# The down product of three MLP chunks as seven block products per weight slab, with GpSimd making the sums

### What is the reference?

```python
D_FF = 4 * D_MODEL
...
def first_block(x, ...):
...
        x = x + merged @ w_out[l]
        h2 = rms_norm(x, norm_mlp[l])
        x = x + jnp.square(jax.nn.relu(h2 @ w_up[l])) @ w_down[l]
    return rms_norm(x, norm_final)
...
def reference(...):
    x = first_block(...)
    return second_block(...)
```

### What does the change do?

In the first three of the four chunks the product of a `w_down` slab with the squares is taken as a 2x2 block product: the slab's rows are split into even and odd blocks of 128 and its 256 columns into two halves; the squares are split the same way by feature block, and by the two halves of the tokens. Seven block products replace eight. Each is 4 row blocks by 3 passes, 12 matmuls of 128x256, so a slab has 84 matmuls of 128x256 in place of 48 of 128x512. GpSimd makes four sums of state blocks (128x256) for each pair of hidden tiles, 16 a chunk, and four sums of weight blocks (128x512) for each slab. ScalarE and VectorE split the seven weight operands of a slab ("units", 128x512 each) one by one where they split a whole slab (128x2048) before, and VectorE adds seven results to `x`, one after the other. Some results share a bank with an earlier one and accumulate in it. The last chunk is as before. The loops over chunks are unrolled on all engines but the one that issues transfers.

```diff
@@ -75,12 +75,23 @@
 WARM = 11
 J_L, JL = 57, 28
 G_X, G_IN, G_A, G_B, G_MERGE, G_OUT, G_MLP = 0, 8, 26, 34, 42, 74, 82
-G_L, GL = 146, 108
+G_L, GL = 122, 108
 F_X, F_IN, F_MERGE, F_OUT, F_MLP = 0, 8, 26, 58, 66
-F_L, FL = 130, 100
+F_L, FL = 106, 100
+FAST = CHUNKS - 1
+G_TAIL, F_TAIL = G_MLP + FAST * KT, F_MLP + FAST * KT
+PRODUCTS = 7
+B11, T1, B21, B22, T2, T3, T4, B12 = range(8)
+OPERAND = (B11, T1, T2, B21, T3, B22, T4)
+HOME = ("x", "z", "x", "y", "x", "z", "x")
+LANDS = ((0, 0), (1, 1), (0, 1), (0, 0), (1, 1), (0, 1), (1, 0))
+COMBINED = {1: 0, 2: 1, 4: 2, 5: 3}
+PLAIN = {0: (0, 0), 3: (1, 0), 6: (1, 1)}
+REUSED = (-8, -10, -2, -14, -2, -4, -2)
+PREPARED = ((), (4,), (), (5,), (6,), (7, 8), (9, 10), (11, 12), (13, 14))
 G_LAST = G_L + (LAYERS - 1) * GL + 100
-H_IN, H_MERGE, H_MLP, H_L, HL = 0, 18, 26, 58, 32
+H_IN, H_MERGE, H_MLP, H_L, HL = 0, 18, 26, 34, 32
...
+    K.hc = at("hc", 16, [P, 2, HALF, PRODUCTS, SEQ // 2], F32R)
+    K.stage = at("stage", 0, [P, 2, 8, SEQ // 2], F32)
+    K.comb = at("comb", 72, [P, 4, SEQ], F32)
...
+def down_slab(c, s):
+    return J_MLP + 8 * c + 4 + s
+def product_bank(K, n):
+    home, odd = HOME[n % PRODUCTS], n // PRODUCTS % 2
+    return {"x": (K.G[2], K.G[1]), "y": (K.G[0], K.T[1]), "z": (K.G[3], K.T[0])}[home][odd][:, 0:SEQ // 2]
+def unit(K, n, part):
+    i = n % PRODUCTS
+    return K.w[:, 1 - i // 4, part, i % 4 * SEQ:(i % 4 + 1) * SEQ].rearrange("p (k c) -> p k c", k=HALF)
+def slab_part(K, j, odd, m):
+    return K.raw[:, j % 2, :].rearrange("p (k e m c) -> p k e m c", k=HALF, e=2, m=2)[:, :, odd, m, :]
+def unit_source(K, n):
+    j, i = down_slab(0, 0) + n // PRODUCTS % 4, n % PRODUCTS
+    if i in COMBINED:
+        return K.comb[:, COMBINED[i], :].rearrange("p (k c) -> p k c", k=HALF)
+    return slab_part(K, j, *PLAIN[i])
...
+    def state_combined(c, i):
+        b, n = K.stage[:, i % 2, :, :], 4 * HALF * c + 4 * i
+        pool.wait_ge(K.h_sq, KT * c + 2 * i + 1)
+        nc.gpsimd.tensor_tensor(b[:, T1, :], b[:, B12, :], b[:, B11, :], ALU.subtract).then_inc(K.h_comb, 1)
+        pool.wait_ge(K.h_sq, KT * c + 2 * i + 2)
+        pool.wait_ge(K.h_comb, n + 1)
+        nc.gpsimd.tensor_tensor(b[:, T2, :], b[:, B22, :], b[:, T1, :], ALU.subtract).then_inc(K.h_comb, 1)
+        nc.gpsimd.tensor_tensor(b[:, T3, :], b[:, B22, :], b[:, B12, :], ALU.subtract).then_inc(K.h_comb, 1)
+        pool.wait_ge(K.h_comb, n + 2)
+        nc.gpsimd.tensor_tensor(b[:, T4, :], b[:, B21, :], b[:, T2, :], ALU.subtract).then_inc(K.h_comb, 1)
+    def weights_combined(c, s):
+        j, n, m = down_slab(c, s), 4 * (4 * c + s), (PRODUCTS - 1) * (4 * c + s - 1)
+        a11, a12, a21, a22 = [slab_part(K, j, odd, f) for f in range(2) for odd in range(2)]
+        s1, s2, s3, s4 = [K.comb[:, i, :].rearrange("p (k c) -> p k c", k=HALF) for i in range(4)]
+        pool.wait_ge(K.w_in_sem[j % 2], j // 2 * 64)
+        if m >= 0:
+            pool.wait_ge(K.unit_lo, m + 2)
+        nc.gpsimd.tensor_tensor(s1, a21, a22, ALU.add).then_inc(K.w_comb, 1)
+        if m >= 0:
+            pool.wait_ge(K.unit_lo, m + 3)
+        pool.wait_ge(K.w_comb, n + 1)
+        nc.gpsimd.tensor_tensor(s2, s1, a11, ALU.subtract).then_inc(K.w_comb, 1)
+        if m >= 0:
+            pool.wait_ge(K.unit_lo, m + 5)
+        nc.gpsimd.tensor_tensor(s3, a11, a21, ALU.subtract).then_inc(K.w_comb, 1)
+        if m >= 0:
+            pool.wait_ge(K.unit_lo, m + 6)
+        pool.wait_ge(K.w_comb, n + 2)
+        nc.gpsimd.tensor_tensor(s4, a12, s2, ALU.subtract).then_inc(K.w_comb, 1)
+    for c in range(FAST):
+        state_combined(c, 0)
+        state_combined(c, 1)
+        weights_combined(c, 0)
+        state_combined(c, 2)
+        state_combined(c, 3)
+        for s in range(1, 4):
+            weights_combined(c, s)
...
+    def state_hi(c, i, first, end, combined):
+        if combined:
+            act.wait_ge(K.h_comb, 4 * HALF * c + 4 * i + combined)
+        else:
+            act.wait_ge(K.h_sq, KT * c + 2 * i + 2)
+        if c:
+            act.wait_ge(K.prod, 4 * PRODUCTS * c)
+        nc.scalar.activation(K.hc[:, 0, i, first:end, :], K.stage[:, i % 2, first:end, :], ACT.Copy).then_inc(K.h_hi, 1)
+    def state_hi_rest(c, i):
+        state_hi(c, i, B21, T2, 0)
+        state_hi(c, i, T2, T3, 2)
+        state_hi(c, i, T3, B12, 4)
+    def unit_hi(c, n):
+        s, i = divmod(n, PRODUCTS)
+        if s:
+            act.wait_ge(K.prod, PRODUCTS * (4 * c + s - 1) + i + 1)
+        elif i in (0, 4):
+            act.wait_ge(K.tile_full, F_MLP + KT * c + (6 if i == 0 else KT))
+        if i == 0:
+            act.wait_ge(K.w_in_sem[down_slab(c, s) % 2], down_slab(c, s) // 2 * 64)
+        if i in COMBINED:
+            act.wait_ge(K.w_comb, 4 * (4 * c + s) + COMBINED[i] + 1)
+        nc.scalar.activation(unit(K, n, 0), unit_source(K, n), ACT.Copy).then_inc(K.w_hi if i == PRODUCTS - 1 else K.unit_hi, 1)
+    def fast_chunk(c):
+        j, f = J_MLP + 8 * c, F_MLP + KT * c
+        for i in range(4):
+            if i == 0 and c:
+                act.wait_ge(K.prod, 4 * PRODUCTS * c)
+            if i < 3:
+                split(Num(j + i + 1), Num(f + 2 * i))
+            else:
+                for n in range(4):
+                    unit_hi(c, n)
+            for k in range(2 * i, 2 * i + 2):
+                act.wait_ge(K.tile_out, G_MLP + KT * c + k + 1)
+                if k % 2 == 0 and 4 * c + i >= 2:
+                    act.wait_ge(K.h_lo, 4 * (4 * c + i - 1))
+                dst = K.stage[:, i % 2, B21:T2, :] if k % 2 else K.stage[:, i % 2, ::B12, :]
+                nc.scalar.activation(dst, K.t[:, k % 3, :].rearrange("p (h c) -> p h c", h=2),
+                                     ACT.Square).then_inc(K.h_sq, 1)
+                if k % 2 == 0:
+                    if i:
+                        state_hi_rest(c, i - 1)
+                    state_hi(c, i, B11, B21, 1)
+        state_hi(c, 3, B21, T2, 0)
+        state_hi(c, 3, T2, T3, 2)
+        unit_hi(c, 4)
+        state_hi(c, 3, T3, B12, 4)
+        for n in range(5, 4 * PRODUCTS):
+            unit_hi(c, n)
+        act.wait_ge(K.prod, PRODUCTS * (4 * c + 3) + 4)
+        split(Num(j + 8), Num(0))
+    for c in range(FAST):
+        fast_chunk(c)
...
+    def state_lo(c, i, first, end, done):
+        dve.wait_ge(K.h_hi, 4 * (HALF * c + i) + done)
+        nc.vector.tensor_tensor(K.hc[:, 1, i, first:end, :], K.stage[:, i % 2, first:end, :],
+                                K.hc[:, 0, i, first:end, :].bitcast(F32), ALU.subtract).then_inc(K.h_lo, 1)
+    def state_lo_rest(c, i):
+        state_lo(c, i, B21, T2, 2)
+        state_lo(c, i, T2, T3, 3)
+        state_lo(c, i, T3, B12, 4)
+    def unit_lo(c, n):
+        s, i = divmod(n, PRODUCTS)
+        if i == PRODUCTS - 1:
+            dve.wait_ge(K.w_hi, down_slab(c, s) + 1 + QA_MORE)
+        else:
+            dve.wait_ge(K.unit_hi, (PRODUCTS - 1) * (4 * c + s) + i + 1)
+        nc.vector.tensor_tensor(unit(K, n, 1), unit_source(K, n), unit(K, n, 0).bitcast(F32),
+                                ALU.subtract).then_inc(K.w_lo if i == PRODUCTS - 1 else K.unit_lo, 1)
+    def product_in(c, n):
+        s, i = divmod(n, PRODUCTS)
+        m, half = LANDS[i]
+        dve.wait_ge(K.prod, 4 * PRODUCTS * c + n + 1)
+        earlier = [e for e in range(i) if LANDS[e] == LANDS[i]]
+        if earlier:
+            dve.wait_ge(K.prod_in, 4 * PRODUCTS * c + n - i + earlier[-1] + 1)
+        x = K.x[:, 2 * s + m, half * SEQ // 2:(half + 1) * SEQ // 2]
+        nc.vector.tensor_tensor(x, product_bank(K, n), x, ALU.add).then_inc(K.prod_in, 1)
+    def fast_chunk(c):
+        j = J_MLP + 8 * c
+        for i in range(4):
+            for k in range(2 * i, 2 * i + 2):
+                if KT * c + k >= 3:
+                    dve.wait_ge(K.h_sq, KT * c + k - 2)
+                rectified(k, Num(G_MLP + KT * c + k), Num(F_MLP + KT * c + k))
+                if k % 2 == 0:
+                    if i:
+                        state_lo_rest(c, i - 1)
+                    state_lo(c, i, B11, B21, 1)
+            if i < 2:
+                split(Num(j + i + 2))
+            if i == 2:
+                for n in range(4):
+                    unit_lo(c, n)
+        product_in(c, 0)
+        state_lo(c, 3, B21, T2, 2)
+        state_lo(c, 3, T2, T3, 3)
+        for n in range(1, 4 * PRODUCTS):
+            if n == 2:
+                state_lo(c, 3, T3, B12, 4)
+            product_in(c, n)
+            for m in PREPARED[n] if n < len(PREPARED) else (n + 6,):
+                if m < 4 * PRODUCTS:
+                    unit_lo(c, m)
+            if n == 4 * PRODUCTS - 3:
+                split(Num(j + 8))
+        split(Num(j + 9))
...
-        eight(Num(J_MLP, (c, 8)), Num(G_MLP, (c, 16)), gx, **first)
-        eight(Num(J_MLP + 4, (c, 8)), Num(G_MLP + 8, (c, 16)), big, split_ready(Num(H_MLP, (c, 8))))
-
-    chunk(0, ready=norm_ready(Num(KT)), norm=(Num(1), Num(S_N2)))
-    with pe.Fori(1, CHUNKS) as c:
-        chunk(c)
```

(122 more changed lines are left out.)

### What did one profiled run look like?

The page is one execution under the profiler, slowest core; times in us unless marked ns, Lnnn a source line. Parts: engine busy times, 40 slices in busy tenths (PEclk is TensorE's granted clock), DMA queues, the critical chain, the costliest instruction groups (busy, mean ns, idle before and its releaser), DMA issues.

```text
span 1453.4 us, 18730 instructions
## 1 busy us (share of the span) xinstructions
PE 1440.3 (99%) x7061; PEld 1204.6 (83%) x7061; DVE 783.5 (54%) x1306; ACT 611.2 (42%) x960; POOL 358.9 (25%) x361
## 2 busy tenths in 40 slices
PE   9999999999999999999999999999999999999999
PEld 7888888888888888888888888888888888888887
DVE  5648864444443434334478795444446879543432
ACT  5436862234332323233434695343333469533221
POOL 3004521011000000000406785121120678510000
PEclk9999999999999999999999999999999999999999
DMA  5564332323322322322232124223323202322232
GB/s 197 83 127 118 105 109 91 112 87 100 107 95 87 110 92 87 115 87 87 73 117 64 30 60 115 88 87 94 110 73 111 71 30 59 112 92 87 87 103 71
DMA packets 161952, 135.60 MB, mean 93 GB/s; under 512 B 35848, under 2 KB 153872, under 8 KB 161872
## 3 DMA queue, kind: packets, MB, share of 16 engines
q1 hardware_dynamic: 161712, 134.47, 31.1%
q10 hardware_dynamic: 160, 0.07, 0.0%
HBM read 124.23 MB, written 2.92 MB: 87 GB/s over the span
## 4 chain that ended last, share of the span: by engine, by line
PE 93%; DVE 3%; ACT 1%; POOL 1%; issue 1%; DVEq 0%; ACTq 0%; POOLq 0%
PE G L1995 72%; PE G L1977 3%; PE G L2419 3%; PE S L1977 3%; PE T L2086 3%; PE G L2110 2%; PE G L2117 2%; PE G L2207 1%; DVE sq L1572 1%; POOL t L875 1%; PE G L2383 1%; PE G L2161 1%; PE G L2043 1%; ACT w L1076 1%; POOL z L971 0%
## 5 line engine op out<-in xcount | busy, mean ns | idle before, releaser
L1995 PE MATMUL G<-gx,w 128*128 128x512 f32 x2928 | 672.3, 390 | 1.3 <-DVE w L1435 1.3
L1995 PEld LDWEIGHTS G<-gx,w 128*128 128x128 f32 x2928 | 548.6, 188 | 116.8 <-DVE w L1435 2.0
L1435 DVE TENSOR_TENSOR w<-raw,w 128x2048 fp32r<-128x2048 f32 (+3 forms) x109 | 247.9, 2274 | 226.0 <-ACT w L1076 225.8
L1076 ACT ACTIVATE w<-raw 128x2048 fp32r<-128x2048 f32 (+2 forms) x111 | 206.0, 1855 | 142.4 <-PE G L1995 109.6
L1995 PE MATMUL G<-kvb,w 128*128 128x512 f32 x960 | 218.4, 389 | 0.0
L1995 PEld LDWEIGHTS G<-kvb,w 128*128 128x128 f32 x960 | 180.2, 188 | 37.4
L875 POOL TENSOR_TENSOR t<-t,rden 128x512 f32<-128x512 f32 (+2 forms) x128 | 108.9, 852 | 112.9 <-DVE rden L1578 110.9
L917 POOL TENSOR_TENSOR t<-sig 128x512 f32<-128x512 f32 x24 | 35.4, 1473 | 338.1 <-DVE sig L1646 338.1
L1015 POOL TENSOR_TENSOR sumsq_f<-sumsq_f,sq_f 128x512 f32<-128x512 f32 x7 | 9.1, 1300 | 333.4 <-ACT sq_f L1106 333.4
L1709 DVE TENSOR_TENSOR x<-G,x 128x512 f32<-128x512 f32 x48 | 33.1, 689 | 103.2 <-PE G L1995 103.2
L1138 ACT ACTIVATE t<-sq,nm 128x512 f32<-128x512 f32 (+3 forms) x128 | 80.1, 626 | 16.9 <-DVE nm L1572 16.4
(11 more groups left out here) (257 smaller groups left out, 1862.0 us busy)
## 6 DMA issues: line engine op xcount, KB each, us to landing
raw<-in_w_in SPq DMA_DIRECT2D x98, 512.0 KB, 7.6
raw<-in_w_up SPq DMA_DIRECT2D x32, 512.0 KB
raw<-in_w_down SPq DMA_DIRECT2D x32, 512.0 KB
raw<-in_w_out SPq DMA_DIRECT2D x24, 512.0 KB
raw<-in_w_attn_proj SPq DMA_DIRECT2D x8, 512.0 KB
raw<-in_w_fourier_proj SPq DMA_DIRECT2D x8, 512.0 KB
biasb<-bias_rows SPq DMA_DIRECT2D x24, 128.0 KB
xin<-in_x SPq DMA_DIRECT2D x4, 512.0 KB, 6.9
```

The source lines that it names most:

```text
L1076: nc.scalar.activation(high, cut(K.raw[:, j % 2, 0:n]), ACT.Copy).then_inc(K.w_hi, 1)
L1435: nc.vector.tensor_tensor(low, cut(K.raw[:, s, 0:n]), high.bitcast(F32), ALU.subtract).then_inc(K.w_lo, 1)
L1995: mm = nc.tensor.matmul(b[:, :], w(p, k), x(q, k), start=(k == i == 0), stop=(k == kts - 1 and i == len(PASSES) - 1))
```

### How fast was the old version?

| What | Value |
|---|---|
| Time, median of 3 | 1455.36 us (1453.21 to 1455.53) |
| The profiled execution's own time | 1455.19 us |
| Its span | 1453.4 us |
| TensorE matmul (PE) busy | 1440.3 us, 99% |
| TensorE weight load (PEld) busy | 1204.6 us, 83% |
| VectorE (DVE) busy | 783.5 us, 54% |
| ScalarE (ACT) busy | 611.2 us, 42% |
| GpSimd (POOL) busy | 358.9 us, 25% |
| Share of PE in the chain that ended last | 93% |
| Granted clock, mean over the span | 0.999 |

### Faster or slower?

The edit cost 1.2% of the run time.

The changed kernel takes 1472.39 us (median of 4, 1468.98 to 1472.9) against 1455.15 us (median of 4, 1453.21 to 1455.53) for the kernel before it: ratio 1.0116, 95% interval 1.0098 to 1.0134. It is 17 us slower.

What follows compares the result with a forecast made beforehand. TensorE was taken to bound the MLP. Each of three chunks gains 3.4 us in its down product and gives back 4.5 us, 3 x 1.1 or about 3 us more than before: 1459 us, range 1447 to 1468.

Steps and rivals of the forecast that it cites:

- The gain of the matmuls: Down product on TensorE: 336 matmuls at 0.120 us need 40.3 us, 3.4 us less a chunk, 10 us for three.
- what each chunk gives back: Down product of each changed chunk: stalls of TensorE cost 4.5 us against 3.4 us gained.
- the start of the down product: There GpSimd works about 8 us without pause, VectorE needs 1.6 us or more a product; TensorE loses about 1.5 us.
- around the third slab: Mid down product: late transfer, 7.6 us or more, holds VectorE, so results are not added nor banks freed; 2.5 to 3 us.
- some tenths: At the way back from the down product to the up product: a loss of some tenths of a us per chunk.
- The mechanism: While GpSimd works, a 128x512 operation of VectorE takes 1.27 us in place of 0.74 us.
- The faster outcome of 1448 us: Slab lands in 5 to 6 us, five products prepared ahead hide VectorE's slowing; about 3 us of stalls; faster's chance 0.36.

### Why was the prediction wrong?

The forecast was 1459 us (1447 to 1468), the time 1472.39 us. The direction of that figure was right, but by a narrow margin (slower had been given a chance of 0.44, faster 0.36), and the loss was almost five times too small: 3.6 us forecast, 17.2 us measured.

- **The main cause is that GpSimd's sums slow VectorE, which splits the operands and empties the banks.** With the sums made on 8 columns the kernel took 1444.95 us; with sums of full size on data that nobody uses and nobody waits for it took 1467.04 us, so their mere running costs 22.1 us by the medians and 19.6 us by the three down phases (each from a chunk's first block product to the next up product), of the 24.8 us that the sums cost there in all. A 128x512 subtraction with both inputs in SBUF took 683 ns with the sums on 8 columns and 1010 ns in the mean with the full-size sums that nobody uses. With the 0.42 us addition of a result that is 1.10 us against 1.43 us for every product of 1.44 us (both are means of single durations, which overlap by some tenths of a us): VectorE had a quarter of its time to spare, and lost all of it on average. While GpSimd worked, most subtractions took 1.4 to 1.6 us and VectorE fell behind.
- **The gain of the matmuls was right, and slightly overstated.** The forecast took 336 matmuls of 128x256 at 0.120 us, 40.3 us for 43.7, about 10 us in all. From start to start a down product of before took 43.5 us, so the term is 3.2 us a chunk and 9.6 us in all. With the sums made on 8 columns the three down phases took 122.7 us in place of 130.6, 7.9 us less; the median time was 10.4 us less, which holds scatter of the executions as well: the profiled ones differ by 7.8 us.
- **The step that failed is the size of what each chunk gives back, forecast as 4.5 us: 1.5 us at the start of the down product, 2.5 to 3 us around the third slab, and some tenths.** It was 10.1, 8.2 and 8.3 us above 40.3 us. The mechanism, VectorE slowed from 0.74 to 1.27 us beside GpSimd, had been read from the trace, but it was charged only to the start of the down product, and too little there. The measured parts in the second chunk: at the start 2.8 us in place of 1.5 (1.0 us before the first product's last quarter, 1.8 us before the fifth product), 2.5 us in three waits around the third slab, 1.5 us over the 48 matmuls at half clock, for which the forecast had no term, and 1.2 us in small pieces. In the first chunk the start alone cost 4.6 us in waits.
- **The wait within the first product was not foreseen.** It was 4.0, 1.0 and 1.0 us. The last quarter of that product needs the square of the seventh hidden tile; the tile's relu stands in VectorE's program behind the low parts of the first four units, and two of those took 2.4 us beside GpSimd in place of the 1.3 us of two undisturbed ones. With the full-size sums on unused data the wait was 2.5, 0.3 and 0.2 us, so 3 of its 6 us came with the sums that ScalarE and VectorE wait for. With the sums on 8 columns it was gone. How much another order alone would save was not tried.
- **The third slab was sized rightly by luck, for a wrong reason.** 2.5 to 3 us were expected because its transfer was taken to start some 9 us into the down product and to need 7.6 us or more. It began when the seventh unit's low part was made (519.3 us, 13.2 us into the down product of the second chunk), and the slab was in use at 524.2, 4.9 us later, 2.6 us before TensorE ran dry. The waits of 1.4, 0.3 and 0.8 us there came from the slowed subtractions; with the sums on 8 columns one wait of 0.8 us was left in three chunks. The faster outcome of 1448 us had been tied to a slab that lands in 5 to 6 us and to a slowing hidden by the products prepared ahead. The first came true, the second did not.
- **The clock was left out.** After waits of 4.0, 1.8 and 1.8 us TensorE was granted 0.50 of its clock for a few microseconds in each chunk. With these waits filled by products that nobody reads the clock stayed at 1.00 and the down phases became 2.5 us shorter.
- The wait for the sums mattered less: 24.8 - 19.6 = 5.2 us of the down phases at most, of which some 2 us came by way of the clock. By kind, the weights' sums (78 us of GpSimd) cost 22.4 us in the down phases and the states' (42 us), with the weights' on 8 columns, 2.4 us.

### What carries over to other kernels?

Before work is given to an idle GpSimd, add up VectorE's load in that stage with every operation that has two SBUF inputs at its slowed duration (1.4 to 1.6 us here in place of 0.68), and ask whether it still keeps the pace of the bottleneck in each few microseconds, not on average. A reduction of matmuls that needs extra sums pays here only while VectorE keeps a reserve: 12.5% fewer columns were worth 7.4% of the down product's time (40.3 us for 43.5), because a matmul of 256 columns took 0.120 us and not half of the 0.227 us of 512 columns, and that was less than the slowing of one helper took away. Where new waits of TensorE appear, look at its granted clock afterwards too. And when two runs are compared, set the changed stage beside the whole: the medians here put 4.7 us on the sums of the squares, the three changed phases 2.4 us.

### What did the runs show of the hardware beyond that?

- The slowing is selective: subtractions with both inputs in SBUF rose from 0.68 to 1.5 us beside GpSimd, additions with one input in PSUM stayed at 0.42 us (423 ns with the sums on 8 columns, 417 ns with whole ones), and so did the relu from PSUM at 0.69 us. GpSimd loses as well: a 128x512 sum took 1.3 us undisturbed and up to 1.74 us.
- A slab of 1 MB was there 4.9 us after its issue when no other transfer was under way; the medians of 7.4 and 7.6 us on the pages belong to the slabs of `w_in` in another stage and are too long for it.
- The gaps that brought the clock down are no simple sum: in the changed kernel idle times of 1.0 and then 1.8 us were followed by half clock in the second chunk, and in the run with the sums on unused data 0.3 and 1.8 us at the same place were not.
- The start of an execution is not always alike. In the profiled execution with the filled waits the first 50 us ran at a mean clock of 1.00 and reached the MLP's first down product at 408.9 us; in that of the changed kernel they ran at 0.97 and reached it at 411.9 us. Of the 3.0 us, all are lost in the first 15 us of the span: the second stretch of 12 matmuls of 128x512 began at 11.85 us in the one and at 14.81 us in the other. Times that differ by 3 us may owe it to the start alone.
